# Routing of a mixture-of-experts layer: choices by comparing in fours, row numbers read straight from PSUM, fewer matmuls of constants, two residual tiles left on chip

**Profiler page.** One profiled execution on the slowest core, in us unless ns is written; L12 is line 12 of the kernel. 1 busy time (PEld: TensorE's weight loads), 2 busy tenths in 40 slices (PEclk: granted clock), 3 DMA queues, 4 the chain that ended last, 5 costly groups with the idle time before them and its releaser, 6 DMA issues.

```text
span 930.3 us, 14638 instructions
## 1 busy us (share of the span) xinstructions
PE 850.0 (91%) x5242; PEld 715.9 (77%) x5242; DVE 646.0 (69%) x1199; ACT 499.5 (54%) x779; POOL 116.6 (13%) x144
## 2 busy tenths in 40 slices
PE   4999799989799999997899999998998799999994
PEld 4999688877778777775788998887887677777752
DVE  5325778875849888888874544356677488888837
ACT  5223456554358888884124654235333487888810
POOL 1500000000213222220000000001002122222200
PEclk8999799998889999998999999999998999999998
DMA  9922100012849999998612512136117499999852
GB/s 282 271 91 92 46 2 7 21 46 76 268 143 336 366 364 364 369 363 311 179 51 90 185 71 94 47 131 227 68 70 262 153 318 367 367 373 363 310 197 94
DMA packets 75523, 182.21 MB, mean 196 GB/s; under 512 B 11584, under 2 KB 31248, under 8 KB 75456
## 3 DMA queue, kind: packets, MB, share of 16 engines
q1 hardware_dynamic: 57440, 136.40, 42.4%
q0 software_dynamic: 13824, 32.04, 9.8%
q10 hardware_dynamic: 4192, 12.91, 3.6%
HBM read 170.42 MB, written 27.39 MB: 213 GB/s over the span
## 4 chain that ended last, share of the span: by engine, by line
PE 56%; DMA 20%; DVE 15%; issue 5%; ACT 4%; ACTq 0%; SPq 0%; DVEq 0%; POOL 0%; POOLq 0%
DMA w_raw<-in_moe_w_gate_dram 15%; PE bank L2025 14%; PE bank L2027 14%; PE bank L2026 14%; DVE w_lo L1549 3%; PE bank L2112 2%; ACT xT_hi L1044 1%; DVE w_lo L1313 1%; DMA arena<-r_d 1%; PE bank L2223 1%; DMA arena<-h_d,idx 1%; ACT w_hi L1031 1%; PE bank L2130 1%; PE bank L2539 1%; PE bank L2357 1%
## 5 line engine op out<-in xcount | busy, mean ns | idle before, releaser
L2025 PE MATMUL bank<-w_hi,xT_hi 128*128 128x512 f32 (+1 forms) x712 | 286.9, 403 | 8.1 <-DVE xT_lo L1713 3.8
L2027 PE MATMUL bank<-w_lo,xT_hi 128*128 128x512 f32 (+1 forms) x712 | 276.5, 388 | 0.0
L2026 PE MATMUL bank<-w_hi,xT_lo 128*128 128x512 f32 (+1 forms) x712 | 275.6, 387 | 0.0
L1549 DVE TENSOR_TENSOR w_lo<-w_raw,w_hi 128x1024 fp32r<-128x1024 f32 x182 | 216.3, 1220 | 8.4 <-ACT w_hi L1031 7.5
L1031 ACT ACTIVATE w_hi<-w_raw 128x1024 fp32r<-128x1024 f32 x182 | 189.7, 1059 | 28.2 <-DMA w_raw<-in_moe_w_gate_dram 15.1
L2025 PEld LDWEIGHTS bank<-w_hi,xT_hi 128*128 128x128 f32 x712 | 135.8, 191 | 35.7 <-DVE xT_lo L1713 4.3
L2027 PEld LDWEIGHTS bank<-w_lo,xT_hi 128*128 128x128 f32 x712 | 135.3, 190 | 28.6
L2026 PEld LDWEIGHTS bank<-w_hi,xT_lo 128*128 128x128 f32 x712 | 136.0, 191 | 24.0
L1313 DVE TENSOR_TENSOR w_lo<-w_raw,w_hi 128x1024 fp32r<-128x1024 f32 x64 | 75.2, 1220 | 57.5 <-ACT w_hi L931 57.5
L2025 PE MATMUL bank<-xT_hi,w_hi 128*128 128x264 f32 x304 | 88.8, 292 | 3.4 <-DVE xT_lo L1319 2.7
L2027 PE MATMUL bank<-xT_lo,w_hi 128*128 128x264 f32 x304 | 88.4, 291 | 0.0
(11 more groups left out here) (284 smaller groups left out, 1082.0 us busy)
## 6 DMA issues: line engine op xcount, KB each, us to landing
w_raw<-in_moe_w_gate_dram SPq DMA_DIRECT2D x64, 512.0 KB, 9.9
w_raw<-in_moe_w_up_dram SPq DMA_DIRECT2D x64, 512.0 KB, 10.1
w_raw<-in_moe_w_down_dram SPq DMA_DIRECT2D x64, 512.0 KB, 9.1
w_raw<-in_gla_w_in_dram SPq DMA_DIRECT2D x24, 512.0 KB, 7.5
arena<-y_d SPq DMA_DIRECT2D x16, 512.0 KB, 6.6
w_raw<-in_attn_w_in_dram SPq DMA_DIRECT2D x12, 512.0 KB, 7.4
h_d<-zrow ACTq DMA_DIRECT2D x10, 512.0 KB, 2.7
w_raw<-in_attn_w_out_dram SPq DMA_DIRECT2D x8, 512.0 KB, 8.5
```

The lines of the kernel that those rows point to most:

```text
L1549: nc.vector.tensor_tensor(split_unit(w_lo, u), raw_unit(u), split_unit(w_hi, u).bitcast(F32), ALU.subtract).then_inc(lo_done, 1)
L2025: nc.tensor.matmul(acc, a_hi, b_hi, start=first, stop=False)
L2026: nc.tensor.matmul(acc, a_lo, b_hi, start=False, stop=False)
L2027: return nc.tensor.matmul(acc, a_hi, b_lo, start=False, stop=last)
```

**Starting point.**

| | us |
|---|---|
| median of 3 runs (lowest to highest) | 930.27 (928.26 to 935.85) |
| the profiled execution | 932.01 |
| its span | 930.3 |
| TensorE matmul busy | 850.0 (91%) |
| VectorE busy | 646.0 (69%) |
| ScalarE busy | 499.5 (54%) |
| GpSimd busy | 116.6 (13%) |
| mean granted TensorE clock | 0.959 of full speed |

**Task.**

```python
def hier_moe(h, w_group, b_group, w_router, b_router, w_gate, w_up, w_down):
    t = h.reshape(-1, D)
    g_logits = t @ w_group + b_group                      # 4 groups
    g_top, g_idx = lax.top_k(softmax(g_logits), 1)        # the best group
    e_all = einsum('td,gde->tge', t, w_router) + b_router # 4 experts in each group
    e_logits = take_along_axis(e_all, g_idx[:, :, None], axis=1)[:, 0]
    e_top, e_idx = lax.top_k(softmax(e_logits), 2)        # the best two of its four
    weight = g_top * (e_top / sum(e_top))
    combine = sum(one_hot(g_idx * 4 + e_idx, 16) * weight[..., None], axis=1)
    hid = silu(einsum('td,edf->tef', t, w_gate)) * einsum('td,edf->tef', t, w_up)
    return einsum('tef,efd->td', hid * combine[:, :, None], w_down)

h = layer_norm(DEEPNORM_ALPHA * h + hier_moe(h, ...), ln_g[i, 1], ln_b[i, 1])
```

**Patch.** The group and the experts are chosen with one set of comparisons of each logit with the other three of its four; the number of wins is the place. The combined mask comes first, then the two single ones and the inputs of the exponentials. Ranks and tables are read in PSUM without a copy; the "-1" of the row numbers is a further matmul of one row (`minus`). Row numbers are one reduction each, and the count of rounds follows after them. The last run of constants before the routing is 20 matmuls instead of 50, in both layers. Of the residual tiles, tiles 2 and 3 stay where the first norm leaves them (`zrow`), and GpSimd loads only tiles 0 and 1; ScalarE scales all of them after the first expert's rows are copied (`x_high(0)`).

```diff
-        at_z = (zrow[:, 0, :], zrow[:, 1, :], ov_dn[0], ov_dn[1], arena[:, tables_at:tables_at + D])
+        at_z = [(ov_dn[0], ov_dn[1], zrow[:, 1 - l, :], zrow[:, l, :], arena[:, tables_at:tables_at + D])
+                for l in range(2)]
...
-                for n in range(TILES):
+                for n in range(2):
                     load_z(n)
...
                 def scale_z(n):
                     R = rows(T[n])
-                    act.wait_ge(comb_z[n % TILES], 16 * (1 + seen(l, n)))
-                    z = z_rows(n)[:R]
+                    if n not in (2, 3):
+                        act.wait_ge(comb_z[n % TILES], 16 * (1 + seen(l, n)))
+                    z = z_rows(l, n)[:R]
                     nc.scalar.activation(z, z, ACT.Copy, scale=ALPHA).then_inc(weighed, 1)
 
+                x_high(0)
                 for n in range(TILES):
                     scale_z(n)
-                x_high(0)
...
-                first_max(lg[:, :, 0:NG], rt_g[:, w, :], rt_c[:, w, :], rt_ohg[:, w, :])
+                v, rk = in_fours(lg), in_fours(rt_rk[:, w, :])
+                N = NT * (1 + NG)
+                beats = rt_beats[:, 0:N * EPG * EPG].rearrange("p (x j i) -> p x j i", j=EPG, i=EPG)
+                for j in range(EPG):
+                    mark(nc.vector.tensor_tensor(beats[:, :, j, 0:j + 1], v[:, :, 0:j + 1],
+                                                 v[:, :, j:j + 1].to_broadcast([P, N, j + 1]), ALU.is_ge))
+                    if j < EPG - 1:
+                        mark(nc.vector.tensor_tensor(beats[:, :, j, j + 1:EPG], v[:, :, j + 1:EPG],
+                                                     v[:, :, j:j + 1].to_broadcast([P, N, EPG - 1 - j]), ALU.is_gt))
+                settle()
+                mark(nc.vector.tensor_reduce(rk.unsqueeze(3), beats, X, ALU.add))
+                settle()
+                mark(nc.vector.tensor_scalar(rt_ohg[:, w, :], rt_rk[:, w, 0:NG], 1.0, None, ALU.is_equal))
+                settle()
+                group = rt_ohg[:, w, :].unsqueeze(3).to_broadcast([P, NT, NG, EPG])
+                place = of_group(rt_rk[:, w, NG:])
+                nc.vector.scalar_tensor_tensor(out=of_group(rt_Mb[:, w, :]), in0=place, scalar=2.5, in1=group,
+                                               op0=ALU.is_lt, op1=ALU.mult).then_inc(chosen, 1)
+                for k in range(2):
+                    mark(nc.vector.scalar_tensor_tensor(out=of_group(rt_M[k][:, w, :]), in0=place, scalar=k + 1.0,
+                                                        in1=group, op0=ALU.is_equal, op1=ALU.mult))
+                mark(nc.vector.tensor_reduce(rt_g[:, w, :], lg[:, :, 0:NG], X, ALU.max))
+                settle()
                 nc.vector.tensor_tensor(rt_dg[:, w, :], lg[:, :, 0:NG], rt_g[:, w, :].to_broadcast([P, NT, NG]),
                                         ALU.subtract).then_inc(exp_asked, 1)
-
-                mark(nc.vector.tensor_tensor(rt_pr[:, w], lg[:, :, NG:].rearrange("p t (g e) -> p t g e", g=NG),
-                                             rt_ohg[:, w, :].unsqueeze(3).to_broadcast([P, NT, NG, EPG]), ALU.mult))
-                settle()
...
-                first_max(rt_z[:, w, :], rt_m1[:, w, :], rt_c[:, w, :], rt_oh[0][:, w, :])
...
-                first_max(rt_a[:, w, :], rt_m2[:, w, :], rt_c[:, w, :], rt_oh[1][:, w, :])
...
-                nc.vector.tensor_tensor(rt_Mb[:, w, :], rt_M[0][:, w, :], rt_M[1][:, w, :],
-                                        ALU.add).then_inc(chosen, 1)
...
-                mark(nc.vector.tensor_copy(rt_rank[:, 0:NT + 1, :], ps_rank[:, 0:NT + 1, :]))
-                settle()
-
                 for k in range(2):
-                    mark(nc.vector.tensor_tensor((rt_q, rt_q2)[k][:, w, :], rt_rank[:, w, :], rt_M[k][:, w, :],
+                    mark(nc.vector.tensor_tensor((rt_q, rt_q2)[k][:, w, :], ps_rank[:, w, :], rt_M[k][:, w, :],
                                                  ALU.mult))
...
-                    own(nc.vector.tensor_copy(tab, ps_tab))
-                    own_done()
-                    own(nc.vector.tensor_tensor(tab[:, :, 1:2], tab[:, :, 0:1], tab[:, :, 1:2], ALU.add))
-                    own_done()
-                    own(nc.vector.tensor_scalar(idx[:, 0, :].unsqueeze(2), tab[:, :, 1:2], -1.0, None, ALU.add))
-                    own_done()
-                    nc.vector.scalar_tensor_tensor(out=idx[:, 1, :].unsqueeze(2), in0=tab[:, :, 1:2], scalar=-1.0,
-                                                   in1=tab[:, :, 2:3], op0=ALU.add, op1=ALU.add
-                                                   ).then_inc(idx_ready[l], 1)
+                        for k in range(2):
+                            nc.vector.tensor_reduce(idx[:, k, :].unsqueeze(2), ps_tab[:, :, 0:2 + k], X, ALU.add
+                                                    ).then_inc(idx_ready[l], 1)
...
                 fill(rt_place, hot_ready)
 
+                mark(nc.vector.tensor_tensor(rt_dM[:, w, :], rt_M[1][:, w, :], rt_M[0][:, w, :], ALU.subtract))
+                settle()
+                mark(nc.vector.tensor_tensor(rt_dM[:, w, :], rt_dM[:, w, :], lg[:, :, NG:], ALU.mult))
+                settle()
+                nc.vector.tensor_reduce(rt_dm[:, w, :], rt_dM[:, w, :], X, ALU.add).then_inc(exp_asked, 1)
+                dve.wait_ge(tab_full[l], 1)
+                read_tables()
+                nc.vector.tensor_reduce(row_of[:], ps_tab[:, NE - 1, 0:2], X, ALU.add)
...
-                keep_busy(50)
+                keep_busy(50 if j < len(order) - 1 else 20)
...
                 def tables():
 
+                    nc.tensor.matmul(ps_tab.rearrange("p e c -> p (e c)"), ones[0:1, :],
+                                     minus[:].rearrange("p e c -> p (e c)"), start=True, stop=False)
...
-                keep_busy((30, 50)[t - TILES + 2])
+                keep_busy((30, 20)[t - TILES + 2])
```

More of the change, by code:

```diff
@@ L108, in build_trunk @@
         slot_id = sb("slot_id", [P, P], BF16)
-        rev4 = sb("rev4", [P, EPG], F32)
+        minus = sb("minus", [1, NE, 3], BF16)
+        row_of = sb("row_of", [P, 1], F32)
         wgt = sb("wgt", [P, TILES + 1, 2], F32)
@@ L485, in moe_steps, with z_rows @@
             step(NE - 1)
-        def z_rows(n):
-            return at_z[n]
+        def z_rows(l, n):
+            return at_z[l][n]
         def y_rows(n, k):
@@ L506, in rounds_of @@
         def rounds_of(eng, l):
-            eng.wait_ge(idx_ready[l], 1)
+            eng.wait_ge(idx_ready[l], 3)
             return eng.value_load(rounds[0:1, 0:1], min_val=0, max_val=ROUNDS - 1)
@@ L639, in _ @@
                            allow_small_or_imprecise_dtypes=True).then_inc(cst, 1)
-            nc.gpsimd.iota(rev4[:], [[-1, EPG]], base=EPG, channel_multiplier=0,
-                           allow_small_or_imprecise_dtypes=True).then_inc(cst, 1)
+            nc.gpsimd.memset(minus[:], 0.0).then_inc(cst, 1)
+            pool.wait_ge(cst, 10 + 3 * TILES)
+            nc.gpsimd.memset(minus[:, :, 0:1], -1.0).then_inc(cst, 1)
             nc.gpsimd.iota(ids[:, :, 0], [[P, TILES + 1]], base=0, channel_multiplier=0,
@@ L679, in load_z @@
                     t = moe_tiles(l)[n]
-                    pool.dma_start(z_rows(n)[:rows(t)], src[cols(t), :]).then_inc(comb_z[n % TILES], 16)
-                for n in range(TILES):
+                    pool.dma_start(z_rows(l, n)[:rows(t)], src[cols(t), :]).then_inc(comb_z[n % TILES], 16)
+                for n in range(2):
                     load_z(n)
@@ L702, in moe_pool @@
                     if b == 2:
-                        nc.gpsimd.iota(token_no, [[1, (TILES + 1) * P]], base=1, channel_multiplier=0,
+                        nc.gpsimd.iota(token_no, [[1, (TILES + 1) * P]], base=0, channel_multiplier=0,
                                        allow_small_or_imprecise_dtypes=True).then_inc(pool_set, 1)
@@ L706, in moe_pool @@
                         pool.wait_ge(pool_set, 3 * l + 3)
+                        pool.wait_ge(idx_ready[l], 2)
                         pool.indirect_dma_start(y_d[l], bass.IndirectOffsetOnAxis(
@@ L727, in more @@
                     if e == 0:
-                        pool.wait_ge(idx_ready[l], r + 1)
+                        pool.wait_ge(idx_ready[l], 2 * r + 3)
                     if q:
@@ L882, in build_trunk @@
         rt_lg = rt_take(RTW, NG + NE)
+        rt_rk = rt_take(RTW, NG + NE)
         rt_g = rt_take(RTW, 1)
-        rt_a = rt_take(RTW, EPG)
         rt_c = rt_take(RTW, EPG)
@@ L888, in build_trunk @@
         rt_dg = rt_take(RTW, NG)
[L889 to L893, removed]
         rt_dm = rt_take(RTW, 1)
         rt_gt = rt_take(RTW, 1)
+        rt_beats = rt[:, rt_at[0]:rt_at[0] + 5 * RTW * EPG * EPG]
         rt_M = [rt_take(RTW, NE) for _ in range(2)]
-        rt_rank = rt_take(RTW + 1, NE)
+        rt_dM = rt_take(RTW, NE)
         rt_q = rt_take(RTW, NE)
@@ L1098, in early_in @@
                     all_stored(act, l)
-                    for n in (2, 3):
```

(77 more changed lines are left out.)

**Estimate beforehand.** It took VectorE's serial routing ahead of the first gather as the bound, with experts behind it on a 98% busy DMA. Savings of 2.65 and 2.8 us, 5.45 off 930.3, gave 925.0 us, between 920.0 and 930.0.

**Effect.** New time over old: 0.9959, so close to no change.

Over 20 executions of each, the changed kernel has a median of 928.83 us (924.83 to 934.71) and the kernel before one of 934.26 us (928.26 to 939.45). The measured ratio is 0.9959 with a 95% interval of 0.9941 to 0.9978: the change saves 3.8 us of 934 (2.1 to 5.5). The two medians lie 5.4 us apart; what follows goes by the ratio and its interval. Executions of one and the same kernel lie up to 11 us apart, so a single profile is read for its stages here and not for its end. Two executions further down, one of a variant at 1307.9 us and one of the kernel before at 1080.9 us, had a far lower mean clock (0.595 and 0.737) and are left out of the ratios.

The account below looks back on a forecast made before the run.

Parts of the forecast that it names:

- an earlier gather moves the whole stream forward: Both layers' routing: VectorE decides when the first expert's rows are gathered; gathering earlier advances the stream, 5.45 us in all.
- the choices shrink from 5.1 us to 2.5 in layer 0 and from 4.95 to 2.2 in layer 1: VectorE's routing, from bias add to the mask of both experts: the new chain saves 2.6 and 2.75 us.
- between the mask and the gather later rank reads cost 0.45 us net a layer, the added matmul for the "-1" 0.1, and the row numbers save 0.6: Each layer, mask to gather: ranks read 0.7 us later less a 0.26 copy, `minus` costs 0.1, one reduction saves 0.6.
- the sum is 2.65 us in layer 0 and 2.8 in layer 1, with nothing against it in layer 1: Routing of both layers: savings on choices and row numbers, less later ranks and the added matmul, give 5.45 us.
- Layer 1's term: Layer 1's routing up to the first expert's gather: its share of the forecast saving, 2.8 us.
- only keeps its latency as it was: DMA queue ahead of the first gather: keeping residual tiles on chip removes 1 MB and leaves the gather's latency unchanged.
- fewer constants would let the clock fall at the first expert, and ScalarE's four scalings delay the second expert's copy, 935 us in the worst case: Strongest opposing case, at the first experts: TensorE idles, its clock halves, scalings add; some 5 us a layer, 935 us.
- The absolute time, 925.0 us: Whole kernel: 5.45 us off 930.3 us, between 920.0 and 930.0; within 1% of before given 0.85.

Follow-up runs that it names:

- the eight kernels: The kernel before, the changed kernel and six follow-up variants of one or the other, with stages read from one profiled execution of each.
- the choices six times over: The changed kernel with the seven comparisons and their reduction made six times, one set behind the other; ratio to the kernel before 1.0089 (1.0053 to 1.0124).

**Why the prediction was right on the mechanism, too high for layer 1 and off in its starting point.**

The main cause of the outcome is a pair. VectorE's shorter routing issues the gather of the first expert's rows 2.9 us sooner in layer 0 and 2.75 us sooner in layer 1. And the two residual tiles that are no longer loaded empty the DMA queue about as much sooner: 1 MB at the 419 GB/s of a full window is 2.5 us, and in layer 0 the DMA share fell from 1.02 at about 256 us of the span instead of 259. So the gather still lands 4.6 to 4.7 us after its issue.

Of either half by itself no gain was measured. With all four residual tiles loaded from HBM ahead of the gather again, and the short routing kept, the rows landed 8.3 and 6.3 us after the issue, the stages up to the first expert were 1.0 us longer than before and the ratio to the kernel before was 0.9999 (0.9966 to 1.0033). With only the tiles kept on chip in the kernel before, the stages were as long as before and the ratio was 1.0017 (0.9997 to 1.0037). Together it was 0.9959 (0.9941 to 0.9978). How much of the routing's part is due to the shorter choices is seen in the stages alone: with the old choices put back into the changed kernel the stages lost 2.2 of their 4.7 us, while the ratio stayed at 0.9965 (0.9938 to 0.9992).

**That an earlier gather moves the whole stream forward: right.** With 15.2 us of added comparisons ahead of the masks, the stages up to the first expert grew by 13.8 us and the kernel by 12.1 (its ratio went from 0.9959 to 1.0089, in five executions; an estimate from the two intervals is 8.4 to 15.9 us). The 98% busy DMA of the experts starts from the first expert and does not hide what stands ahead of it.

**That the choices shrink from 5.1 us to 2.5 in layer 0 and from 4.95 to 2.2 in layer 1: right in layer 0, short in layer 1.** Measured from the add of the bias to the mask are 2.40 and 2.72 us. In layer 1 the one-operand comparison of 128x16 elements waited for GpSimd's memset and took 0.70 us, not 0.17.

**That between the mask and the gather later rank reads cost 0.45 us net a layer, the added matmul for the "-1" 0.1, and the row numbers save 0.6: nearly right.** From the ranks to the table matmuls the loss is 0.10 us in layer 0 and 0.4 in layer 1, where 0.55 was forecast; writing the row numbers takes 0.30 us and not 0.85, and from the tables to the gather the gain is 0.31 and 0.9.

**That the sum is 2.65 us in layer 0 and 2.8 in layer 1, with nothing against it in layer 1: this is the step that failed.** From the bias add to the low part of the first expert's rows (VectorE's half of their split, the last step before the weight matmuls), layer 0 gained 3.08 us and layer 1 gained 1.63. Layer 1's term was mis-sized by 1.2 us: 0.53 for GpSimd's memset, which held VectorE's comparison, 0.41 for a gather that landed in 4.73 and not 4.32 us, and 0.70 because the granted clock was down to half for part of the first transposes and the matmuls behind them (transposes 1.87 us, not 1.16), less 0.47 gained elsewhere. None of these three was in the sum. Together the stages gained 4.7 us instead of 5.45, and the kernel 3.8 (2.1 to 5.5). Layer 0's 3.08 hides a small piece of luck: 0.15 us of it is a gather that landed sooner.

In the two profiled executions not all of the 4.7 us arrives at the end. The work ahead of layer 0's stage was 0.5 us shorter; the work behind the stage took 0.2 us more in layer 0 and 1.5 us more in layer 1 (199.7 us to the end against 198.2), which leaves the 3.5 us between the spans. Over the eight kernels this last stretch takes 198.0 to 199.7 us, and no run isolates what lengthens it.

**That keeping two tiles on chip "only keeps its latency as it was": right, and more than the wording gave it.** The gather's latency was 4.64 and 4.73 us, against 4.79 and 4.32. Without that part the rows landed 8.3 and 6.3 us after the issue and no gain was left in the stages; the prediction did not say that its own 5.45 us depended on it.

**That fewer constants would let the clock fall at the first expert, and ScalarE's four scalings delay the second expert's copy, 935 us in the worst case: seen only in part.** In layer 1 the clock fell to half for some 3 us from the first transposes on. With 50 constants in place of 20 they had the full clock, but so they had in three of the five kernels with 20, so the constants are not shown to be the cause. Those 50 delayed the ranks of layer 1, and its stage was 0.57 us longer. The scalings did no harm: the second expert's low part came 6.28 us after the first's in both layers, against 6.29 and 6.33 before, and the copy for layer 1's second expert waited for TensorE (1.48 us of idle ahead of it). They do harm once they wait for tiles: with all four loads issued behind the first two gathers, the second expert's low part came 7.42 and 7.61 us after the first's.

**The absolute time, 925.0 us: the starting point failed too.** It was worked out as 5.45 us off 930.3 us, the span of one execution, which is also the median of three runs (930.27 us). Over 20 runs the kernel before has 934.26 us. From there to 925.0 would be 9.3 us, and 3.8 were measured. As a share the forecast of -0.57% lies at the edge of the measured interval (-0.59 to -0.22%). Three runs, 928.26 to 935.85 us, did not fix the starting point well enough for a difference of 5 us; that 928.83 us still came out between 920.0 and 930.0 owes something to luck, as the changed kernel's 20 executions reach from 924.83 to 934.71.

**What to carry to other kernels.**

When a serial chain ahead of a DMA is shortened, look at what the DMA queue still holds at the new issue time: here the chain and the queue ended together, and with either one shortened alone no gain was measured. A load that nobody needs yet belongs behind the load that the next stage waits for; in this kernel that brought the first rows in 4.5 and 4.25 us although all the bytes were moved. Then look at who waits for the postponed load: here ScalarE's scalings did, ahead of the second expert's copy, which came 2.5 us later in the two layers together. To learn what a chain is worth where executions scatter by 1%, lengthen it several times and measure the slope.

**What the runs showed of the hardware.**

**A small VectorE operation held by a GpSimd memset.** In layer 1 the comparison of 128x16 fp32 elements in SBUF with a constant ended with the memset of 128x2048 elements whenever it began inside it. In the changed kernel it took 0.70 us (to 714.09, the memset to 714.06); in the kernel with four loads:

```profile
720.20 1.82 POOL L687 MEMSET arena<- 128x2048 f32 x1
...
720.77 1.29 DVE L1582 TENSOR_SCALAR arena<-arena 128x16 f32<-128x16 f32 x1
```

and with 50 constants 0.38 us (to 711.56, the memset to 711.53). Made after the memset, it took 0.17 us with the choices six times over and 0.18 with the loads behind the gathers. The 128x20 comparison of layer 0 took 0.17 to 0.18 us inside the memset in three kernels, and the two-operand comparisons and the reductions beside the memset were not held in either layer. The Trainium skill says on "SBUF — State Buffer", under "Who interferes with whom", that `copy`, `cast` and `tensor_scalar` can enter modes that use the port pair shared with GpSimd where their operands meet the conditions, and that the one that comes second "fully blocks", while `tensor_reduce` never contends on trn2. Layer 1 agrees, with 0.70 us for 0.17; that the shape is what spares layer 0 no run here isolates.

**The gather's time depends on what is queued.** From its start to the transposes the first gather of 128 rows took 4.1 to 4.8 us in seven of the eight kernels, in both layers, and 8.3 and 6.3 us where four residual loads stood ahead of an early gather. The Trainium skill says on "DMA: Bandwidth & Descriptors", under "Issuing engines are not separate DMA queues", that DMAs initiated by ScalarE, SyncE or GpSimd run on the same 16 DMA engines and interleave. The case agrees: with the four loads ahead, the DMA share was 0.98 up to 262 us and 0.34 from there to 265, and the rows landed at 264.9; in the changed kernel it was 1.02 up to 256 us and 0.56 from there to 259, and they landed at 259.0. Behind a queue already at 0.29 (256 to 259 us, with the loads behind the gathers) the same gather still took 4.50 us.

**The clock differs from execution to execution.** Over its 20 executions the changed kernel had mean granted clocks of 0.950 to 0.967, and the slower ones tend to have the lower clock (934.71 us at 0.950, 924.83 at 0.967). In the profile of the kernel before the clock was full over layer 1's first transposes (1.16 us); in that of the changed kernel it was at half for most of them (1.87 us), and 0.81 over the 9 us around them, although TensorE had idled 2.79 us ahead of them in the first and 2.27 us in the second. Such shifts are of the size of the gain; how much of the scatter they make, and so of the interval's width of 3.4 us, no run isolates.
